# Rests of gate weight units 1 to 7: made by VectorE inside the attention steps instead of by GpSimd beside them

## The edit

VectorE makes the rests of gate units 1 to 7: in the attention unit that has step 4k+2 it waits for the high part of gate unit k+1 and subtracts, after emptying the conditioning tiles of the unit and before copying out its output rows. GpSimd leaves these seven out, and keeps the others. TensorE waits for a semaphore of their own.

```diff
+        def lo_by_vector(n):
+            return units[n][0] == "gate" and units[n][1] > 0
...
@@ gpsimd
+            by_pool = [d for d, n in enumerate(products) if not lo_by_vector(n)]
...
-            for d in range(3, n_lo - 2):
-                lo_weights(d)
+            for d in by_pool:
+                if 3 <= d < n_lo - 2:
+                    lo_weights(d)
...
@@ vector, in the loop over the attention units
                 for j in ada_of(u):
                     ada_tile(j)
+                for n in steps_of(u):
+                    if n % 4 == 2 and n < 28:
+                        m = unit_no["gate", n // 4 + 1]
+                        _, _, q, hi = units[m]
+                        dve.wait_ge(w_hi_ready, products.index(m) + 1)
+                        dve.tensor_tensor(split[q][:, :], slot(q), split[hi][:, :].bitcast(F32),
+                                          ALU.subtract).then_inc(gate_lo_ready, 1)
                 if u == NU - 1:
...
                 out_rows(u)
...
@@ tensor, weights(kind, u)
-                pe.wait_ge(w_lo_ready, products.index(n) + 1)
+                if lo_by_vector(n):
+                    pe.wait_ge(gate_lo_ready, u)
+                else:
+                    pe.wait_ge(w_lo_ready, sum(1 for m in products[:products.index(n) + 1] if not lo_by_vector(m)))
                 return split[hi], split[q]
```

More of the change, by code:

```diff
@@ L283, in build @@
         h_ready, h_hi_ready, h_lo_ready = sem("h_ready"), sem("h_hi_ready"), sem("h_lo_ready")
-        w_hi_ready, w_lo_ready = sem("w_hi_ready"), sem("w_lo_ready")
+        w_hi_ready, w_lo_ready, gate_lo_ready = sem("w_hi_ready"), sem("w_lo_ready"), sem("gate_lo_ready")
         m_hi_ready, m_lo_ready = sem("m_hi_ready"), sem("m_lo_ready")
```

## The program it belongs to

```python
def token_mixer(h, ...):
    proj = h @ w_in + b_in
    ...
    ya = diff_attention(...)             # 4 heads, 512 x 512, causal over chunks
    yb = sliding_window_attention(...)   # 8 query heads, 2 key heads, window 128
    gates = sigmoid(h @ w_gate + b_gate).reshape(B, S, 2, D)
    merged = gates[:, :, 0] * (ya @ w_branch_a) + gates[:, :, 1] * (yb @ w_branch_b)
    return merged @ w_out

x = x + g1 * token_mixer(modulate(rms_norm(x, norm1_g), sh1, sc1), ...)
x = x + g2 * channel_mixer(modulate(rms_norm(x, norm2_g), sh2, sc2), ...)
return rms_norm(x, final_norm_g)
```

## Where the time went without the edit

| | before |
|---|---|
| median of 3 runs | 1285.05 us (1280.8 to 1286.9) |
| profiled execution, its own time | 1279.16 us |
| its span | 1277.4 us |
| PE busy | 1114.9 us (87%) |
| DVE busy | 984.0 us (77%) |
| ACT busy | 760.9 us (60%) |
| POOL busy | 454.5 us (36%) |

### Profiler output for the unedited kernel

How to read it: one execution, slowest core, us unless ns; L and a number is a source line. 1 busy time by engine, 2 the same in 40 slices (tenths; PEclk the granted TensorE clock), 3 DMA queues, 4 the chain that set the end, 5 groups by cost and what they waited for, 6 DMA issues and landing times.

```text
span 1277.4 us, 16583 instructions
## 1 busy us (share of the span) xinstructions
PE 1114.9 (87%) x5548; PEld 893.8 (70%) x5549; DVE 984.0 (77%) x1345; ACT 760.9 (60%) x1010; POOL 454.5 (36%) x205
## 2 busy tenths in 40 slices
PE   3689998988889989899999899889899999899980
PEld 3569876677778764588887777777777777777770
DVE  6733368877675445999998898889888889888857
ACT  3385533443452122588887777777777777777752
POOL 1243402121277001033444444444444444444310
PEclk9799988989999989999999999999999999999995
DMA  9433253544336553689999899999998999998955
GB/s 298 143 119 100 66 165 99 168 130 146 119 132 224 205 208 153 244 317 355 368 344 339 335 350 347 332 352 332 335 342 318 342 349 336 328 353 309 333 153 189
DMA packets 101946, 324.88 MB, mean 254 GB/s; under 512 B 16131, under 2 KB 58238, under 8 KB 75903
## 3 DMA queue, kind: packets, MB, share of 16 engines
q1 hardware_dynamic: 80735, 284.25, 59.0%
q0 software_dynamic: 21152, 39.88, 12.4%
HBM read 315.12 MB, written 45.63 MB: 282 GB/s over the span
## 4 chain that ended last, share of the span: by engine, by line
PE 48%; DMA 30%; DVE 13%; issue 4%; ACT 3%; SPq 2%; DVEq 0%; ACTq 0%
DMA wring<-in_w_exp_down_dram 26%; PE psum L1546 13%; PE psum L1548 13%; PE psum L1547 13%; PE psum L1810 2%; PE psum L1855 2%; DMA wring<-in_w_exp_up_dram 2%; DVE m_hi L1397 1%; SPq L444 1%; DVE sums_onehot L1003 1%; DMA wring<-in_w_ada_dram 1%; DVE wring L1117 1%; DVE ring_r L1405 1%; DMA wring<-in_w_in_dram 1%; PE psum L1639 1%
## 5 line engine op out<-in xcount | busy, mean ns | idle before, releaser
L650 POOL DMA_INDIRECT ffn_sum<-gate_b,idx_i x67 | 155.6, 2322 | 382.5 <-ACT gate_b L895 359.9
L1547 PE MATMUL psum<-ring_r,m_hi 128*128 128x512 f32 x536 | 211.4, 394 | 0.0
L600 POOL TENSOR_TENSOR w_lo<-wring,w_hi 128x2048 fp32r<-128x2048 f32 x25 | 115.9, 4640 | 267.0 <-ACT w_hi L704 267.0
L640 POOL DMA_INDIRECT G<-xn_scratch,idx_i x67 | 158.7, 2369 | 79.5 <-DVE idx_i L1380 53.0
L1405 DVE TENSOR_TENSOR ring_r<-wring,h_hi 128x2048 fp32r<-128x2048 f32 x68 | 154.5, 2287 | 22.1 <-ACT h_hi L849 21.2
L1405 DVE TENSOR_TENSOR ring_r<-wring,h_lo 128x2048 fp32r<-128x2048 f32 x66 | 150.2, 2288 | 18.3 <-ACT h_lo L849 17.4
L849 ACT ACTIVATE h_hi<-wring 128x2048 fp32r<-128x2048 f32 x68 | 129.7, 1923 | 47.3 <-DMA wring<-in_w_exp_up_dram 38.6
L849 ACT ACTIVATE h_lo<-wring 128x2048 fp32r<-128x2048 f32 x66 | 126.3, 1924 | 44.6 <-DMA wring<-in_w_exp_up_dram 38.4
L1546 PE MATMUL psum<-h_hi,w_hi 128*128 128x512 f32 x296 | 125.4, 424 | 24.6 <-DVE mod L1017 8.2
L1546 PE MATMUL psum<-h_hi,m_hi 128*128 128x512 f32 x272 | 110.0, 404 | 18.6 <-DVE m_hi L1397 18.6
L1546 PE MATMUL psum<-h_lo,m_hi 128*128 128x512 f32 x264 | 107.4, 407 | 19.7 <-DVE m_hi L1397 19.7
(11 more groups left out here) (282 smaller groups left out, 2470.2 us busy)
## 6 DMA issues: line engine op xcount, KB each, us to landing
wring<-in_w_exp_gate_dram SPq DMA_DIRECT2D x67, 1024.0 KB, 26.7
wring<-in_w_exp_up_dram SPq DMA_DIRECT2D x67, 1024.0 KB, 30.1
wring<-in_w_exp_down_dram SPq DMA_DIRECT2D x67, 1024.0 KB, 29.7
wring<-in_w_ada_dram SPq DMA_DIRECT2D x24, 1024.0 KB, 5.9
wring<-in_w_in_dram SPq DMA_DIRECT2D x9, 1024.0 KB, 5.4
wring<-in_w_gate_dram SPq DMA_DIRECT2D x8, 1024.0 KB, 5.3
x_sb<-in_x_dram SPq DMA_DIRECT2D x8, 512.0 KB, 9.1
wring<-in_w_out_dram SPq DMA_DIRECT2D x4, 1024.0 KB, 9.3
```

The lines of the kernel that those rows point to most:

```text
L600: pool.tensor_tensor(split[q][:, :], slot(q), split[hi][:, :].bitcast(F32), ALU.subtract).then_inc(w_lo_ready, 1)
L640: pool.indirect_dma_start(out=x_exp[:, j % DEPTH, :], out_offset=None, in_=xn2_d[:, :], in_offset=bass.IndirectOffsetOnAxis(ap=idx_i[:, j: ...
L650: pool.indirect_dma_start(out=sum_d[j % 2][:, :], out_offset=bass.IndirectOffsetOnAxis(ap=idx_i[:, j:j + 1], axis=0), in_=y_bufs[j % 2], i ...
L1547: pe.matmul(out, lhs[0], rhs[1], start=False, stop=False)
```

## Forecast, written ahead of the run

TensorE was taken to set the pace in the attention steps, stopping for VectorE, which GpSimd holds. Gains of 8, 4 and 1 to 3 us, less a part VectorE takes back, were counted as 12 us: 1273 us, range 1263 to 1281.

## On the chip

Run time went down by 1.5%.

With the change the kernel takes 1265.84 us (median of 4 runs, 1261.87 to 1266.87) against 1285.97 us (4 runs, 1280.8 to 1287.1). The ratio is 0.9845, 95% interval 0.9811 to 0.9880, so 15 to 24 us are gained. The profiled execution took 1265.27 us, its span is 1263.5 us.

The account below looks back on a forecast made before the run.

Parts of the forecast that it names:

- The cause: Attention steps, about 172 to 356 us: GpSimd's subtractions hold VectorE, whose results TensorE awaits; 21.7 us of idle time to be had.
- the undisturbed 512-wide scaling: VectorE's scaling of the probabilities: about 0.65 us if undisturbed, estimated from the 384-wide ones, against 3.35 us beside GpSimd.
- Three waits ahead of the scores: TensorE's scores wait for VectorE's held 512-wide scalings; removing three waits of 2.6 us gives 8 us.
- The other four held instructions: Four stalls of small instructions in VectorE's own row of work give some 1 us each net of the new subtraction, 4 us.
- most of VectorE's 16 us would be hidden behind TensorE's work: Differential steps: seven added subtractions of 2.29 us mostly hide while TensorE does a gate product of some 3 us.
- VectorE takes a part back: VectorE, 87% busy from 180 to 260 us, takes back part of the summed gains; 12 us counted in all.
- Clock, 1 to 3 us: Attention steps: fewer gaps recover part of the granted clock, 0.87 to 0.98 in windows from 180 to 340 us.
- The way to the other side: VectorE is itself the limit, half its 16 us come out on the path, stalls mostly hidden: 1293 us; slower had 0.04.

## Looking back

### Why the prediction was right, and where it missed

The forecast was 1273 us (1263 to 1281) and faster with a chance of 0.75; the kernel takes 1265.84 us, 20.1 us less than the 1285.97 us beside it, where 12 us less than 1285 was forecast.

**The cause was named rightly.** The main cause of the gain is that VectorE's instructions in the attention steps are no longer held by GpSimd's subtractions. In the trace of before seven VectorE instructions took 2.7 to 4.4 us each where they need 0.16 to 0.55 us, and each of them ended within 0.3 us of the end of GpSimd's instruction beside it; 20.7 us were lost so. The forecast took 0.65 us for the undisturbed 512-wide scaling, worked out from narrower ones; it is 0.55 us. With the seven subtractions made by neither engine the kernel took 1253.1 us against 1283.6 us, 30.5 us less. With GpSimd making them as before and VectorE doing an instruction of the same shape in the new place as well, it took 1291.4 us. So it is not the new place that helps, it is GpSimd's absence.

**Three waits ahead of the scores, 2.6 us each, 8 us in all: nearly so.** The three waits, 7.7 us together, are gone. The total fell by 6.1 us, from 10.3 to 4.2 us, as short waits of at most 0.47 us came in other places; 2.57 us of what is left were there before and have nothing to do with GpSimd.

**The other four held instructions, some 4 us net: about right, with a price that was not foreseen.** The wait ahead of the gate products fell from 11.4 to 5.9 us, by 5.5 us, and what is left is mostly a new wait of 4.1 us for the rest that VectorE makes. In the window heads' steps the subtraction stands behind the conditioning sums, and TensorE needs it soon after.

**That most of VectorE's 16 us would be hidden behind TensorE's work: wrong.** This is the step that failed. Without its seven subtractions (16.0 us) the attention stage is 11.3 us shorter, 158.7 instead of 170.0 us. Of these, 5.8 us are time in which TensorE had no work and 5.5 us are its busy time, at a granted clock of 0.97 in place of 1.00. The forecast took TensorE to set the pace in these steps. But with the change VectorE is busy for 72 of the 80 us from 180 to 260 us (71 before, 88% and not the 87% of the forecast), and the chain of waits runs almost only through VectorE from 178 to 230 us. Slack in front of one output copy is not slack in the queue: what is added there delays the next combination. The forecast did say that VectorE takes a part back, but its terms add up to 13 to 15 us and it counted 12, so this part got only 1 to 3 us.

**Clock, 1 to 3 us: too small.** The same 853 matmuls of the stage took 162.4 us before, 156.9 us after and 151.4 us with neither engine making the rests, at granted clocks of 0.93, 0.97 and 1.00; about 50, 20 and 2 of the gate product's matmuls started 0.43 us behind the one before them, the others 0.23 us. So some 5.5 us of the 14.9 us that the stage gave are clock, and 9.4 us are time without work. After a wait of 2.64 us matmuls started 0.43 us apart in place of 0.23, so a wait can cost more than its length. This is how GpSimd's 20.7 us of holding cost 26.2 us in the stage: TensorE's time without work fell by 15.1 us when neither engine made the rests, and its busy time by 11.1 us. How much of the clock is the luck of one execution is open: a wait of 2.57 us that all the kernels have at the start of the stage was followed by nine such slow starts before, four after and none with neither.

**The sum.** Holding was undersized and VectorE's cost as well, and these offset, by luck: 26 us less 11 us is 15 us in the stage, near the forecast's 12 us. The rest of the difference between the medians, some 3 to 5 us, is not in the two traces: the stages behind the attention last 918.9 and 919.6 us. The traced execution of before took 1279.2 us, less than any timed one, and what the slower ones lost was not traced.

**The way to the other side** (VectorE as the limit, the stalls mostly hidden, 1293 us) had one half right: VectorE does limit part of the stage. Its price for VectorE's work, half of the 16 us, was nearer to the measured 11 us than the forecast's own. It failed on the other half, as the stalls were not hidden. With GpSimd's seven left in place and VectorE's work added, so that nothing was won back, the kernel took 1291.4 us.

### What to carry to other kernels

When GpSimd works in SBUF beside a VectorE that others wait for, look for VectorE instructions that are long for their size and end together with GpSimd's; they show no idle time, so the waits of other engines, not VectorE's own, tell what they cost. Moving the work to VectorE paid here, where it cost VectorE less time (16.0 us) than it had lost by being held (20.7 us). But most of what was added to a queue that is 90% busy came out on the path (11 of 16 us), and the kernel in which neither engine did the work shows that another place for it, off both engines, would be worth up to 12.7 us more. Count a wait of TensorE with its clock: here over a third of the gain in the stage (5.5 of 14.9 us) was matmuls at the upper level.

### What the runs showed of the hardware

- GpSimd's 128x2048 subtraction (4.5 to 4.6 us) holds a VectorE instruction whatever its size: 128x2 (4.37 us in place of 0.17), 128x4 (3.15 in place of 0.16) and 128x512 (3.35 in place of 0.55). The small ones end with it, one of 128x2048 ends 2.16 us behind it.
- Not every VectorE instruction is held: at 213.45 us, amid a GpSimd subtraction that runs from 212.16 to 216.73 us, a reciprocal of 128x2 took its usual 0.17 us. The scaling behind it was the one that stood. The Trainium skill ("SBUF — State Buffer", Who interferes with whom) makes the same cut: instructions with two inputs in SBUF, or in a mode that uses both ports, need the shared pair, and others don't. No row here shows in which mode an instruction ran.
- In the traced stage GpSimd's seven subtractions cost 26.2 us without VectorE's and 26.0 us with them, VectorE's seven 11.3 us without GpSimd's and 11.0 us with them; by the medians of the whole kernel it is 30.5 and 25.6 us, and 12.7 and 7.8 us. Parts of the change do not add up in the traces: three units in the differential steps gave 3.9 us and three in the window steps 0.3 us, where all seven gave 14.9 us. The granted clock was 0.92 in both parts, 0.93 before and 0.97 with all seven.
- Equal waits of TensorE are not followed by equal clocks: behind 2.57 us of waiting at the same place nine matmuls started 0.43 us apart in one kernel, four in another and none in a third.
